# Triangular inverse of a token mixer: first product written across halves and interleaved with the other batch's sum, its copy back shared by ScalarE and VectorE

**Profile.** One profiled execution on the slowest core, in us unless ns is written; L12 is line 12 of the kernel. 1 busy time (PEld: TensorE's weight loads), 2 busy tenths in 40 slices (PEclk: granted clock), 3 DMA queues, 4 the chain that ended last, 5 costly groups with the idle time before them and its releaser, 6 DMA issues. The chain is left out here.

```text
span 2668.7 us, 61243 instructions; the slowest of 8 cores (2638.7 to 2668.7 us)
## 1 busy us (share of the span) xinstructions
PE 2371.8 (89%) x27540; PEld 1995.3 (75%) x27540; DVE 1348.8 (51%) x2441; ACT 641.2 (24%) x1097; POOL 430.0 (16%) x405
## 2 busy tenths in 40 slices
PE   4684999999985999999999995899998899999998
PEld 2564989999984888888888885899998854444443
DVE  5773787877633455555556452211011667444443
ACT  3231212121243544444444431002000111000001
POOL 0101000000001323323422330000000023332331
PEclk9786999999998989999999996899999999999998
DMA  8847677666561111011011003667787789999996
GB/s 273 255 152 233 240 259 260 239 251 246 177 190 40 44 49 32 20 49 38 14 49 47 5 8 112 243 222 268 274 289 252 247 293 340 338 334 341 335 342 215
DMA packets 106036, 507.94 MB, mean 190 GB/s; under 512 B 19392, under 2 KB 32288, under 8 KB 57904
## 3 DMA queue, kind: packets, MB, share of 16 engines
q1 hardware_dynamic: 73552, 311.92, 34.3%
q0 software_dynamic: 24640, 173.62, 19.2%
q10 hardware_dynamic: 7584, 18.48, 1.9%
HBM read 482.49 MB, written 21.50 MB: 189 GB/s over the span
## 5 line engine op out<-in xcount | busy, mean ns | idle before, releaser
L130 PE MATMUL kvr_ps<-h_hi,kvr_w_hi 128*128 128x320 f32 (+1 forms) x1280 | 312.7, 309 | 57.7 <-DVE kvr_w_lo L119 57.3
L2367 DVE CUSTOM_DVE_ANT_0 e_prod<-e_u,e_h_ps 128x1024 f32<-128x1024 f32 x160 | 195.3, 1221 | 251.4 <-DMA e_u<-in_u_tab,e_ids 219.3
L130 PE MATMUL kvr_ps<-h_lo,kvr_w_hi 128*128 128x320 f32 (+1 forms) x1280 | 308.6, 306 | 0.0
L130 PE MATMUL kvr_ps<-h_hi,kvr_w_lo 128*128 128x320 f32 (+1 forms) x1280 | 308.3, 306 | 0.0
L142 DVE CUSTOM_DVE_ANT_0 kvr_prod<-kvr_ada,cond_rows 128x2048 f32<-128x2048 f32 x128 | 292.9, 2288 | 2.2
L2160 PE MATMUL e_o_ps<-e_v,e_act 128*80 128x512 f32 x640 | 288.3, 593 | 0.5 <-DVE e_act L2357 0.5
L130 PEld LDWEIGHTS kvr_ps<-h_hi,kvr_w_hi 128*128 128x128 f32 x1280 | 224.7, 193 | 65.8 <-DVE kvr_w_lo L119 35.8
L130 PEld LDWEIGHTS kvr_ps<-h_lo,kvr_w_hi 128*128 128x128 f32 x1280 | 225.7, 193 | 0.0
L1317 POOL TENSOR_TENSOR r_m_l<-r_m,r_masks 128x768 f32<-128x768 f32 x80 | 156.2, 1956 | 430.2 <-PE r_bank L916 201.2
L130 PEld LDWEIGHTS kvr_ps<-h_hi,kvr_w_lo 128*128 128x128 f32 x1280 | 225.2, 193 | 0.0
L119 DVE TENSOR_TENSOR kvr_w_lo<-kvr_w_raw,kvr_w_hi 128x1024 fp32r<-128x1024 f32 x96 | 117.5, 1224 | 206.1 <-ACT kvr_w_hi L115 206.1
(11 more groups left out here) (364 smaller groups left out, 4034.8 us busy)
## 6 DMA issues: line engine op xcount, KB each, us to landing
own_w<-in_w_own SPq DMA_DIRECT2D x114, 1024.0 KB, 5.5
kvr_ada<-in_w_ada_rows SPq DMA_DIRECT2D x64, 1024.0 KB, 6.6
kvr_w_raw<-in_w_kvr SPq DMA_DIRECT2D x96, 512.0 KB, 6.9
fr_rows<-in_w_ada_rows SPq DMA_DIRECT2D x20, 1024.0 KB, 9.6
s_kv<-kvr_out ACTq DMA_DIRECT2D x32, 416.0 KB, 2.4
fr_ada<-in_w_ada_early SPq DMA_DIRECT2D x12, 1024.0 KB, 12.3
r_kv<-s_kv SPq DMA_DIRECT2D x28, 416.0 KB, 4.2
x_in<-in_x SPq DMA_DIRECT2D x16, 320.0 KB, 12.1
```

Source lines behind the costliest of these rows:

```text
L130: last = pe.matmul(out[:, bank, 0:t1 - t0], w, x[:, slot * UK + k, t0:t1], start=(slot == 0 and k == 0 and n == 0), stop=(slot == 1 and k ...
L2367: dve.tensor_tensor_reduce(prod[:], u[:, t % SLOTS, half * HALF_D:(half + 1) * HALF_D], h_ps[:, half, :], 1.0, 0.0, ALU.mult, ALU.add, sco ...
```

**Old kernel.**

| what | before |
| --- | --- |
| time, median of 3 runs (lowest to highest) | 2673.32 us (2670.59 to 2677.68) |
| span of the profiled execution, slowest core | 2668.7 us |
| spans of the cores | 2638.7 to 2668.7 us |
| TensorE busy over the span | 2371.8 us (89%) |
| VectorE busy over the span | 1348.8 us (51%) |
| ScalarE busy over the span | 641.2 us (24%) |
| first products of the inverse, L916 | 4160 records, 146.5 us, 227 ns each |
| second products of the inverse, L930 | 4160 records, 134.7 us, 219 ns each |
| copies from PSUM to `t_sb`, L1126, 128x768 and 128x896 | 811 and 919 ns each |
| granted TensorE clock from 1095 to 1138 us (one inverse) | 1.00 |

**Reference program.**

```python
def step(S, inp):
    r_t, w_t, k_t, v_t, a_t, b_t = inp
    sa = jnp.einsum('bhvk,bhk->bhv', S, a_t)
    S = S * w_t[:, :, None, :] + sa[..., None] * b_t[:, :, None, :] + v_t[..., None] * k_t[:, :, None, :]
    return S, jnp.einsum('bhvk,bhk->bhv', S, r_t)
```

**Modification.** The first product of matrix f (partitions `half(f)`) is written to the other half of PSUM, `half(1 - f)`, while the second product stays in its own half. The inverse now runs in 11 steps: step k interleaves, matrix by matrix, the second products of the batch of step k - 1 with the first products of the batch of step k. ScalarE copies the upper half of the first product back to the lower partitions of `t_sb`, and VectorE copies the lower half to the upper partitions, on its own semaphore. The ten parts of the preparation follow steps 0 to 9 on TensorE and ScalarE; VectorE's three parts follow steps 5, 8 and 9 of its loop; GpSimd's two follow all masks. The squares of the preparation come after its first two sigmoids, and TensorE's wait for the bonus moves to the carry.

```diff
 def inverse_pe(pe, i, prep):
-    for level in range(1, LEVELS_DONE + 1):
-        for b, stacks in enumerate(BATCHES):
-            done = 2 * (level - 1) + b
-            pe.wait_ge(x_ready, 10 * i + done + 1)
-            pe.wait_ge(ml_done, 10 * i + done + 1)
...
-                    for f in range(2):
-                        last = pe.matmul(pair_of(level, 0, b)[half(f), at:at + TOK], m_l[half(f), u, :], x[half(f), u, :],
-                                         start=True, stop=True)
-            last.then_inc(mx_out, 1)
-            prep(4 * (level - 1) + b)
-        for b, stacks in enumerate(BATCHES):
...
-            pe.wait_ge(mx_in, 10 * i + done + 1)
...
-                    for f in range(2):
-                        last = pe.matmul(pair_of(level, 1, b)[half(f), at:at + TOK], t_sb[half(f), u, :], xt[half(f), u, :],
-                                         start=True, stop=True)
-            last.then_inc(add_out, 1)
-            prep(4 * (level - 1) + 2 + b)
+    for k in range(STEPS + 1):
+        summed = units_in((k - 1) % 2) if k else ()
+        turned = units_in(k % 2) if k < STEPS else ()
+        if k:
+            pe.wait_ge(mx_in, STEPS * i + k)
+            pe.wait_ge(mx_in_low, STEPS * i + k)
...
+        if k < STEPS:
+            pe.wait_ge(x_ready, STEPS * i + k + 1)
+            pe.wait_ge(ml_done, STEPS * i + k + 1)
+        else:
+            pe.wait_ge(xt_ready, 12 * i + 11)
+        for n in range(max(len(summed), len(turned))):
+            if n < len(summed):
+                for f in range(2):
+                    last_sum = pe.matmul(sum_pair[half(f), n * TOK:(n + 1) * TOK], t_sb[half(f), summed[n], :],
+                                         xt[half(f), summed[n], :], start=True, stop=True)
+                if n == len(summed) - 1:
+                    last_sum.then_inc(add_out, 1)
+            if n < len(turned):
+                for f in range(2):
+                    last_t = pe.matmul(t_pair[half(1 - f), n * TOK:(n + 1) * TOK], m_l[half(f), turned[n], :],
+                                       x[half(f), turned[n], :], start=True, stop=True)
+                if n == len(turned) - 1:
+                    last_t.then_inc(mx_out, 1)
+        if k < STEPS:
+            prep(k)

 def inverse_act(act, i, prep):
-            act.activation(t_sb[:, batch(b)].rearrange("p u t -> p (u t)"), in_pair(level, 0, b), ACT.Copy
-                           ).then_inc(mx_in, 1)
+    for k in range(STEPS):
+        b = k % 2
+        act.wait_ge(mx_out, STEPS * i + k + 1)
+        if k >= 2:
+            act.wait_ge(add_out, STEPS * i + k - 1)
+        act.activation(t_sb[half(0), batch(b)].rearrange("p u t -> p (u t)"), t_pair[half(1), 0:count(b) * TOK], ACT.Copy
+                       ).then_inc(mx_in, 1)
+        prep(k)

+def take_lower_half(dve, i, k):
+    b = k % 2
+    dve.wait_ge(mx_out, STEPS * i + k + 1)
+    if k >= 2:
+        dve.wait_ge(add_out, STEPS * i + k - 1)
+    dve.tensor_copy(t_sb[half(1), batch(b)].rearrange("p u t -> p (u t)"), t_pair[half(0), 0:count(b) * TOK]
+                    ).then_inc(mx_in_low, 1)

 def inverse_dve(dve, i, prep):
+    for k in range(STEPS):
+        flat = lambda t: t[:, batch(k % 2)].rearrange("p u t -> p (u t)")
+        if k == 0:
+            take_lower_half(dve, i, 0)
+        if k + 1 < STEPS:
+            take_lower_half(dve, i, k + 1)
+        dve.wait_ge(add_out, STEPS * i + k + 1)
+        dve.tensor_tensor(flat(xt), flat(xt), sum_pair[:, 0:count(k % 2) * TOK], ALU.add).then_inc(xt_ready, 1)
+        if k < STEPS - 2:
+            dve.wait_ge(xt_ready, 12 * i + 2 + k + 1)
+            dve.transpose(flat(x), flat(xt)).then_inc(x_ready, 1)
+        prep(k)
```

More of the change, by code:

```diff
@@ L595 @@
 PREP_PE = ("w0", "w1", "a0", "a1", "sq0", "sq1", "cum00", "cum01", "cum10", "cum11")
-PREP_ACT = ("square0", "square1", "sg0", "sg1", "aa0", "aa1", "log0", "log1", "root0", "root1",
+PREP_ACT = ("sg0", "sg1", "square0", "square1", "aa0", "aa1", "log0", "log1", "root0", "root1",
             "em00", "em01", "em10", "em11", "rate0", "rate1")
@@ L599 @@
 PREP_POOL = ("aa_kk0", "aa_kk1", "kd0", "kd1")
-PREP_AT = {0: 0, 2: 1, 4: 2, 6: 3, 8: 4, 9: 5, 12: 6, 13: 7, 14: 8, 16: 9}
-DVE_PREP_AT = {11: 5, 15: 7, 19: 9}
+DVE_PREP_AFTER = {5: 5, 8: 7, 9: 9}
 def units_of(s):
@@ L729, in rwkv @@
         ml_done, xt_part, xt_ready, x_ready = sem("ml"), sem("xt_part"), sem("xt"), sem("x")
-        mx_out, mx_in, add_out = sem("mx_out"), sem("mx_in"), sem("add_out")
+        mx_out, mx_in, mx_in_low, add_out = sem("mx_out"), sem("mx_in"), sem("mx_in_low"), sem("add_out")
         g_out, g_in, pq_out, pt_in, q_in = sem("g_out"), sem("g_in"), sem("pq_out"), sem("pt_in"), sem("q_in")
@@ L763, in rwkv @@
         count = lambda b: batch(b).stop - batch(b).start
[L765 to L771, removed]
+        t_pair, sum_pair = (bank[:, 2 * n:2 * n + 2].rearrange("p a n -> p (a n)") for n in range(2))
+        STEPS = 2 * LEVELS_DONE
+        units_in = lambda b: tuple(u for s in BATCHES[b] for u in range(UNITS * s, UNITS * s + units_of(s)))
         def decay_low_pe(pe, i, n):
@@ L904, in inverse_pe @@
         def inverse_pe(pe, i, prep):
-            for level in range(1, LEVELS_DONE + 1):
-                for b, stacks in enumerate(BATCHES):
-                    done = 2 * (level - 1) + b
-                    pe.wait_ge(x_ready, 10 * i + done + 1)
-                    pe.wait_ge(ml_done, 10 * i + done + 1)
[L910 to L914, removed]
-                            for f in range(2):
-                                last = pe.matmul(pair_of(level, 0, b)[half(f), at:at + TOK], m_l[half(f), u, :], x[half(f), u, :],
-                                                 start=True, stop=True)
-                    last.then_inc(mx_out, 1)
-                    prep(4 * (level - 1) + b)
-                for b, stacks in enumerate(BATCHES):
[L921 to L924, removed]
-                    pe.wait_ge(mx_in, 10 * i + done + 1)
-                    for s in stacks:
-                        for u in range(UNITS * s, UNITS * s + units_of(s)):
-                            at = (u - batch(b).start) * TOK
-                            for f in range(2):
-                                last = pe.matmul(pair_of(level, 1, b)[half(f), at:at + TOK], t_sb[half(f), u, :], xt[half(f), u, :],
-                                                 start=True, stop=True)
-                    last.then_inc(add_out, 1)
-                    prep(4 * (level - 1) + 2 + b)
@@ new lines, in inverse_pe @@
+            for k in range(STEPS + 1):
[5 more added lines that the diff above has]
+                if k == 0:
+                    pe.wait_ge(tok_in, NS * (i + 1))
+                if k == 1:
+                    pe.wait_ge(set_in, NS * (i + 1))
+                if k < STEPS:
[18 more added lines that the diff above has]
+                    prep(k)
@@ L953, in carry_pe @@
             if s == 0:
+                pe.wait_ge(bonus_in, i + 1)
                 if i + 1 < N_GROUPS:
@@ L1053, in prepare_act @@
                     wait_dve(act, i - 1, "e_h")
-                for p in range(PAIRS):
-                    act.activation(root(p), kv[:, p, 0, :], ACT.Square, scale=param(PAIRS * i + p, 0)).then_inc(prep_act, 1)
                 wait_pe(act, i, "w0")
@@ L1062, in prepare_act @@
                 act.activation(sg[:, LAST, 0:P], aux[:, 1, 0:P], ACT.Sigmoid).then_inc(prep_act, 1)
+                for p in range(PAIRS):
+                    act.activation(root(p), kv[:, p, 0, :], ACT.Square, scale=param(PAIRS * i + p, 0)).then_inc(prep_act, 1)
             if k in (2, 3):
@@ L1119, in inverse_act @@
         def inverse_act(act, i, prep):
[L1120 to L1125, removed]
-                    act.activation(t_sb[:, batch(b)].rearrange("p u t -> p (u t)"), in_pair(level, 0, b), ACT.Copy
-                                   ).then_inc(mx_in, 1)
-                    prep(4 * (level - 1) + b)
-                for b in range(2):
-                    prep(4 * (level - 1) + 2 + b)
+            for k in range(STEPS):
[6 more added lines that the diff above has]
+                prep(k)
         def solve_act(act, i):
@@ L1220, in first_inverse_dve @@
             dve.transpose(flat(x), flat(xt)).then_inc(x_ready, 1)
-        def inverse_dve(dve, i, prep):
[L1223 to L1234, removed]
+        def take_lower_half(dve, i, k):
[5 more added lines that the diff above has]
+                            ).then_inc(mx_in_low, 1)
+        def inverse_dve(dve, i, prep):
+            for k in range(STEPS):
+                flat = lambda t: t[:, batch(k % 2)].rearrange("p u t -> p (u t)")
+                if k == 0:
+                    take_lower_half(dve, i, 0)
[7 more added lines that the diff above has]
+                prep(k)
         def carry_dve(dve, i, s):
@@ L1320, in inverse_pool @@
                     coefficients_pool(pool, i)
-                if level in (4, 5):
```

(9 more changed lines are left out.)

**Estimate beforehand.** The prediction took TensorE to bound the inverse before the change, most of its saving turning into waiting. It summed +3 us over seven groups and +12 in the last to +15, put 2 on the clock: 2690 us, likely 2664 to 2724.

**Outcome.** Slower: a run takes 2.0% more time than it did.

The changed kernel took 2730.78 us (median of four runs, 2729.19 to 2732.72) against 2675.5 us before: a ratio of 1.0203, with a 95% interval from 1.0177 to 1.0228. It is slower by about 55 us, where 2690 us was forecast. Some executions of any of these kernels are a few per cent longer, with a lower granted clock on one die or on both; the times given are medians of all executions, the ratios compare the others alone.

What follows compares the result with a forecast made beforehand.

Steps and rivals of the forecast that it cites:

- TensorE bound the inverse before the change: Inverse before the change: 54.1 us from first product to the solve's first, with hardly a gap on TensorE.
- Rotating over four 64x64 quarters makes a step of 104 records take 1.85 us instead of 3.3: Middle steps of the inverse: 1.85 us instead of 3.3, taking some 13 us of TensorE work out of each group.
- VectorE's copy priced like the add beside it, 0.9 to 1.0 us: Between two steps VectorE copies a half (0.9 to 1.0 us), adds (0.96) and transposes (0.98): 3.1 us for the mean batch.
- The chance kept for a copy of half that price: Rival for VectorE's copy: half price, step 4.5 us, eight groups gain about 4 us each, 2655 us; chance of faster 0.20.
- A step every 5.0 us: Inverse steps: 1.85 + 3.1 + 0.05 = 5.0 us each, preparation hidden inside; a group takes 53.2 us, against 54.1.
- Preparation that ends later on VectorE and ScalarE gives back the 0.9 us gained and perhaps 0.5 us more in a group, +3 us in all: Preparation pieces ending later in the inverse return the group's gain and perhaps 0.5 us more: +3 us over seven groups.
- The last group 12 us longer: Last group, without preparation: two steps take 10.0 us where its levels took 7.44; 49.2 us against 37.6, +12 us.
- 2 us for a lower clock: Longer idle on TensorE might lower its granted clock, adding on the slow side: 2 us.

**Why the prediction was wrong.**

The change made the kernel slower by 2.0% (ratio 1.0203, 1.0177 to 1.0228), 2730.78 us. The forecast was slower, 2690 us, at most 2724. The direction was right, and so was the mechanism, TensorE waiting for VectorE between two steps; three terms of the sum were too small. The preparation that ends later was counted up to the solve only, where it also makes TensorE wait 2.0 us in each of seven solves, 14 us in all. The lower clock was put at 2 us and cost 9 to 18. The last group was put at +12 us; it was +17 at nearly full clock, and +25.7 with the clock.

**The main cause** is that TensorE now stands still in nearly every step until VectorE has done its part, and that VectorE's copy of one half is in that part. Two steps of the inverse are joined through VectorE: it copies (0.95 or 1.08 us), adds (0.95 or 1.09) and transposes (0.98 or 1.11), and only then can TensorE begin the next step. TensorE waited 106.0 us for that transpose on the slowest core, against 6.8 us before. With the copy taken from VectorE and put on ScalarE, behind ScalarE's own, where it runs beside the add and the transpose, the kernel took 2683.89 us and was level with the one before on the same chip (ratio 0.9994, 0.9979 to 1.001): by the ratios some 56 us less than the change, with what the shorter gap gives back in clock.

The copy makes the difference between slower and level, but it isn't the only cost. With the first product in its own half again, one whole copy by ScalarE and none by VectorE, the new order of the work was all that was left of the change (with two pairs of PSUM banks where three took turns), and the kernel was as slow (ratio 1.0211, 1.0184 to 1.0238). The order costs 2.1%, the rotation over four quarters with both copies on ScalarE gains that back, and the copy on VectorE loses it again.

**TensorE bound the inverse before the change:** right. The granted clock was 1.00 and TensorE busy for 41.70 of 43 us.

**Rotating over four 64x64 quarters makes a step of 104 records take 1.85 us instead of 3.3:** right, 1.85 us at full clock. With the first product written to its own half again, and so without the rotation, the distance of two steps was 5.3 us though VectorE had no copy to make. The gain on TensorE and the copy on VectorE cancel. The Trainium skill says in "TensorEngine Tiling (Array Packing)", under Key Properties, that different tiles can execute weight loads and matmuls in parallel; the trace agrees, with a new record about every 16 ns. The same page of the Trainium skill says, under PSUM Bottleneck, that tiling speeds up TensorE but not the evacuation of PSUM, and advises ScalarE and VectorE both for that. Here the sharing cost time: dividing the copy by partitions left each part as long as the whole (ScalarE took 0.81 us for 64x768 and 0.81 for 128x768, VectorE 0.95 for 64x768), and put one part on the engine that TensorE waits for.

**VectorE's copy priced like the add beside it, 0.9 to 1.0 us:** right, 0.95 and 1.08 us. The chance kept for a copy of half that price was not needed. The Trainium skill says in "VectorE: DVE Perf Modes", under Why PSUM operands drop a tier, that an operand in PSUM caps 32-bit floats at the lowest rate; the trace agrees, with 0.95 us for a copy of 768 columns and 0.95 for an add of as many.

**A step every 5.0 us:** too short. At full clock, with extra products in TensorE's waits, the steps came alternately after 4.9 and 5.5 us, 5.2 in the mean. What was left out is the time from the end of the transpose to the first product: 0.26 us (1120.34 to 1120.60 us in the third inverse), where 0.05 was taken from the kernel before. TensorE's part was priced well: VectorE starts its copy 1.68 or 1.91 us after a step begins, 1.8 in the mean, for the 1.85 of the sum. Eight steps so came 1.6 us later than forecast. The second step began some 6.5 to 6.8 us after the first in place of 7.5, which by luck took back half of it.

**Preparation that ends later on VectorE and ScalarE gives back the 0.9 us gained and perhaps 0.5 us more in a group, +3 us in all:** right as far as it was counted, and the step that failed behind it. The forecast counted from the first product to the first product of the solve, 53.2 us and about 54.5 with what is given back. At full clock, with the waits filled, this took 54.6 us in the mean of the seven groups (53.6 before), and 56.0 with the change's clock. But the loss goes on behind that product. VectorE has a part of the preparation to do before the last sum and another after it, and single instructions take up to 2.30 us in place of 0.55 while GpSimd multiplies beside it. TensorE then waits 2.0 us in each of the seven solves, 13.9 us in all, where the kernel before has no such wait. The same 14 us stand in every kernel with the new order of the preparation, with whichever engine copies and with or without extra products. Counted to VectorE's last sum, the inverse takes 57.8 us, or 56.4 with the waits filled, against 53.4: +4.4 us, or +3.0 at full clock. That GpSimd's work is what makes VectorE's longer is read from their standing side by side; no run separates them.

**The last group 12 us longer:** it was 25.7 us longer, 63.2 us for 37.5, where 49.2 us was forecast. With the waits filled it took 54.4 us, so that 8.8 us of it are the clock's, and at nearly full clock (0.94) it was still 5 us over the forecast, with steps of 5.1 to 5.8 us.

**2 us for a lower clock:** too little. After each step TensorE now waits over 3 us in the last group, and the granted clock there was 0.61, against 0.96; most of its steps took 3.25 us, at 1.2 GHz for most or all of their length. Some steps of other groups went the same way, at 6.1 to 6.9 us a step. With extra products in the waits the clock came back to 0.94 there, the last inverse took 54.4 us instead of 63.2, and the stage of the inverses was 18 us shorter, of the 60 us that the change had added, in the mean of the cores; the measured time fell by about 9 us (ratio 1.0169, 1.0132 to 1.0205), which its interval does not tell from the change. With both the copy moved and the waits filled the ratio was 0.9957 (0.994 to 0.9973), against 0.9994 with the copy moved alone, so that the clock is worth 0.4 points there too. The Trainium skill says in "TensorE: Matmul & The Clock Gate", under What's actually happening, that half rate is the default state and activity releases the full one; the trace agrees, with 0.61 without the extra products and 0.94 with them.

Written as a sum for the slowest cores of the two profiles: +30.8 us in the first seven inverses, +25.7 in the last, +4 elsewhere, 61 us in the stage; the forecast was +3, +12 and 0, with 2 for the clock. Filling the waits, which leaves the copy, keeps +21, +17 and -1 of it on the core of its profile.

From the last sum of one group to the next inverse, all seven together, 11 to 17 us were added in the mean of the cores in the three kernels whose VectorE copies nothing, and 3 us or nothing in the two where it does. The wait of 14 us is in all of them. Where VectorE copies, the last sum, up to which an inverse is counted here, comes 2 us late, so that the inverse is counted 2 us longer and what follows 2 us shorter.

What stays open: the exact share of the clock, between 9 and 18 us; what makes the 0.26 us before the first product; and what the new order would cost with GpSimd's and VectorE's preparation left where it was, which no run tried.

**What to carry to other kernels.**

Before work is moved to a second engine to share it, look whether that engine stands in the chain that joins two steps: 1.0 us put there took back all that 1.45 us saved on the busiest engine had gained. Before two batches are drawn into one step, look whether one of them had covered the other's wait: here that order alone cost 2.1%. A copy divided by partitions is not shorter; only fewer columns made it so here (0.81 us for 768, 0.91 for 896, on ScalarE). And where a change turns work of TensorE into waiting, price the steps at half clock too, above all in a stretch with nothing else to run.

**What the runs showed of the hardware that was not expected.**

With the first product in its own half, the granted clock of the last inverse was 0.99 on the slowest core, with TensorE busy for 31.55 of 50 us (us, busy time of TensorE, its weight loads, VectorE, ScalarE and GpSimd, then the clock):

```profile
1620.00:1670.00 50.00, 31.55 (x1006) 30.37 (x1004) 17.66 (x18) 8.64 (x10) 18.18 (x19) 0.99 0.01 3
```

On one other core it was 0.97 over the whole inverse, like on this one, and on the other six 0.85 to 0.89. With both copies on ScalarE and the rotation kept it was 0.67, with TensorE busy for 27.08 of 49 us, and 0.63 to 0.70 over the inverse on the eight cores. A kernel whose waits were shorter than the change's so still ran at the lower level for much of its last inverse. Why the two differ this much was not tested.

From the end of VectorE's transpose to the first product that waits for it there were 0.26 us in the changed kernel, and 0.05 us in the one before. In the changed one, four waits on semaphores stand ahead of the products where two stood. With the first product in its own half there are three, and 0.10 us. Whether their number is the reason was not tested by itself.

VectorE's instruction of 1.02 us took 1.78 us, and one of 0.55 us took 2.30, while GpSimd multiplied tiles of 128x832; GpSimd's two multiplications took 4.83 us together, where they took 3.86 before.
